# Mixing by 256-column matmuls over two banks, with two layer norm blocks on GpSimd and an earlier place for the scores

## What was changed

- The mixing writes the products with the high and the low part of the spatial weights side by side, by one 256-column matmul for each chunk, and adds the third product by a 128-column one; the chunks 0 and 1 go to `misc`, 2 and 3 to the bank of the next pair's first unit. VectorE adds the halves and the bias, in four operations.
- The mixing waits for that bank, so the fifth unit is scaled ahead of the fold. The next pair's first unit waits for the reading (`mix_read`).
- The scores of the next pair stand between the high and the remainder passes of the eighth unit, not behind it.
- The layer norm blocks 2 and 3 are made on GpSimd, in place, in the prologue; their high parts are taken in the prologue too.
- VectorE scales the seventh unit ahead of reading the mixing, and masks the next scores ahead of the product with u.
- There are ten warm-up matmuls instead of eight, and their input is set first.

```diff
-        sw_hi = sb("sw_hi", [P, KC, P], F32R)
-        sw_lo = sb("sw_lo", [P, KC, P], F32R)
+        sw_both = sb("sw_both", [P, KC, 2, P], F32R)
+        sw_hi, sw_lo = sw_both[:, :, 0, :], sw_both[:, :, 1, :]
...
+            def late_norm(n):
+
+                e = v_tok[:, n, :]
+                nc.gpsimd.tensor_scalar(e, e, ln_mv[:, n, 0:1], ln_rstd[:, n:n + 1], ALU.subtract, ALU.mult)
+                pool.drain()
+                nc.gpsimd.tensor_tensor(e, e, ln_g[:, :], ALU.mult)
+                pool.drain()
+                nc.gpsimd.tensor_tensor(e, e, ln_b[:, :], ALU.add).then_inc(ln_late, 1)
                 pool.drain()
...
+                pool.wait_ge(ln_in, l * 48 + 48)
+                pool.wait_ge(ln_scaled, l + 1)
+                for n in (2, 3):
+                    late_norm(n)
...
-            def mix(n_misc, j, l):
+            def mix(at, n_misc, j, l):
 
                 pe.wait_ge(sw_ok, l + 1)
                 pe.wait_ge(ln_ok, l * NT + NT)
                 pe.wait_ge(misc_free, n_misc + 1)
+                pe.wait_ge(bank_free[at.slot(8)], at.round(8))
                 for n in range(NT):
-                    cut = slice(n * P, (n + 1) * P)
-                    mm(misc[:, cut], yb_hi[:, j, cut], sw_hi[:, j, :], start=True, stop=False)
-                    mm(misc[:, cut], yb_hi[:, j, cut], sw_lo[:, j, :], start=False, stop=False)
-                    last = mm(misc[:, cut], yb_lo[:, j, cut], sw_hi[:, j, :], start=False, stop=True)
+                    cut, base = slice(n * P, (n + 1) * P), n % 2 * 2 * P
+                    dst = misc if n < 2 else bank[at.slot(8)]
+                    mm(dst[:, base:base + 2 * P], yb_hi[:, j, cut], sw_both[:, j, :, :].rearrange("p a t -> p (a t)"),
+                       start=True, stop=False, skip_group_check=True)
+                    last = mm(dst[:, base:base + P], yb_lo[:, j, cut], sw_hi[:, j, :], start=False, stop=True,
+                              skip_group_check=True)
                 last.then_inc(misc_done, 1)
...
-                    unit(at, 7, xh, xl)
-                    scores(h3 + 6, pairs + 1, 0)
+                    unit(at, 7, xh, xl, between=lambda: scores(h3 + 6, pairs + 1, 0))
+                    pe.wait_ge(mix_read, pairs + 1)
                     unit(pl["A"](j + 1), 0, xh, xl)
...
                 softplus_logs(l * 24)
+                ln_round(l, 2)
+                ln_round(l, 3)
                 fold_halves(l * 24)
...
                     softplus_sum(h3 + 3)
                     yc_add(heads, 0)
-                    if j == 0:
-                        layer_norm_lo(3)
+                    scaled(at, 4, S1[:, :])
                     fold_sums(heads + 1)
-                    scaled(at, 4, S1[:, :])
...
                     convolution()
-                    mixed(m0 + M_MIX, j1)
-                    split_lo(at, 9)
-
                     scaled(at, 6, S2[:, :])
                     dve.drain()
                     dve.sem_inc(u_raw, 1)
+                    mixed(at, m0 + M_MIX, j1)
+                    split_lo(at, 9)
+
                     attention_lo(h3 + 3)
+                    causal(h3 + 6)
                     with_u(pairs)
                     ya_rest()
                     scaled(at, 7, flat(gates))
                     split_lo(at, 10)
-                    causal(h3 + 6)
                     yb_rest()
...
-                def mixed(n_misc, j1):
+                def mixed(at, n_misc, j1):
 
                     dve.wait_ge(misc_done, n_misc + 1)
-                    b = sgu_bias[:, j1, :].broadcast_to([P, NT, P])
-                    tt(N0[:, :].rearrange("p (n t) -> p n t", n=NT), misc[:, :].rearrange("p (n t) -> p n t", n=NT),
-                       b, ALU.add).then_inc(misc_free, 1)
+                    halves = [(N0[:, h * 2 * P:h * 2 * P + 2 * P].rearrange("p (n t) -> p n t", n=2),
+                               src[:, :].rearrange("p (n a t) -> p n a t", n=2, a=2))
+                              for h, src in enumerate((misc, bank[at.slot(8)]))]
+                    for dst, parts in halves:
+                        tt(dst, parts[:, :, 0, :], sgu_bias[:, j1, :].broadcast_to([P, 2, P]), ALU.add)
+                    dve.drain()
+                    tt(halves[0][0], halves[0][0], halves[0][1][:, :, 1, :], ALU.add).then_inc(misc_free, 1)
+                    tt(halves[1][0], halves[1][0], halves[1][1][:, :, 1, :], ALU.add).then_inc(mix_read, 1)
```

More of the change, by code:

```diff
@@ L65 @@
 S_COLS = [(0, 512), (512, 512), (1024, 256)]
-WARM = 8
+WARM = 10
 M_P, M_PAIR, M_PAIR_LAST = 2, 5, 2
@@ L214, in build, with ln_block @@
         bank_yb, bank_sq = z[0], z[1]
+        def ln_block(n):
+            return (S0[:, :], S1[:, :], v_tok[:, 2, :], v_tok[:, 3, :])[n].rearrange("p (g c) -> p g c", g=KC)
         sv_acc = [z[0], z[1], z[2], bank[3]]
@@ L255, in build @@
         ln_chain = sem("ln_chain")
+        ln_scaled = sem("ln_scaled")
         ln_pre = sem("ln_pre")
+        ln_late = sem("ln_late")
         ln_hi = sem("ln_hi")
@@ L301, in build @@
         yb_bank_free = sem("yb_bank_free")
+        mix_read = sem("mix_read")
         silu_in = sem("silu_in")
@@ L678, in pair @@
                         unit(at, 5, xh, xl)
-                        mix(m0 + M_LAST_MIX, j, l)
+                        mix(at, m0 + M_LAST_MIX, j, l)
                         return
@@ L687, in pair @@
                     unit(at, 5, xh, xl)
-                    mix(m0 + M_MIX, j, l)
+                    mix(at, m0 + M_MIX, j, l)
                     unit(at, 6, xh, xl)
                     cumulate(h3 + 3, heads + 1)
-                    unit(at, 7, xh, xl)
-                    scores(h3 + 6, pairs + 1, 0)
+                    unit(at, 7, xh, xl, between=lambda: scores(h3 + 6, pairs + 1, 0))
+                    pe.wait_ge(mix_read, pairs + 1)
                     unit(pl["A"](j + 1), 0, xh, xl)
@@ L720, in merge @@
                         pe.wait_ge(yb_ok, l * KC + KC)
+                        pe.wait_ge(mix_read, l * PAIRS + PAIRS)
                     pe.wait_ge(yb_bank_free, l * KD + m + 1)
@@ L885, in ln_round @@
             def ln_round(l, n):
-                act.wait_ge(ln_pre, l * NT + n + 1)
-                af(yb_hi[:, :, n * P:(n + 1) * P], (S0, S1)[n % 2][:, :].rearrange("p (g c) -> p g c", g=KC),
-                   ACT.Copy).then_inc(ln_hi, 1)
+                if n < 2:
+                    act.wait_ge(ln_pre, l * 2 + n + 1)
+                else:
+                    act.wait_ge(ln_late, l * 2 + n - 1)
+                af(yb_hi[:, :, n * P:(n + 1) * P], ln_block(n), ACT.Copy).then_inc(ln_hi, 1)
             act.dma_start(par[:, :], params[0]).then_inc(par_in, 16)
@@ L1009, in pair @@
                         head_square(heads + 3, QT)
-                    if j == 0:
-                        ln_round(l, 2)
                     split_hi(at, 3)
@@ L1048, in pair @@
                     act.wait_ge(qk_nrm, heads + 4)
-                    if j == 0:
-                        ln_round(l, 3)
                     yc_half(m0 + M_E0)
@@ L1272, in k_rest @@
                 last.then_inc(k_ok, 1)
+            nc.vector.memset(N0[:, 0:P], -1.0).then_inc(warm_in, 1)
             dve.sem_inc(unit_done, RAW)
@@ L1279, in _ @@
                 dve.sem_inc(s, 1)
-            nc.vector.memset(N0[:, 0:P], -1.0).then_inc(warm_in, 1)
             nc.vector.memset(eps[:, :], EPS)
@@ L1341, in layer_norm @@
                 def layer_norm(n):
-                    e = (S0, S1)[n % 2]
-                    if n >= 2:
-                        dve.drain()
+                    e = (S0, S1)[n]
                     stt(e[:, :], v_tok[:, n, :], ln_mv[:, n, 0:1], ln_g[:, :], ALU.subtract, ALU.mult)
@@ L1351, in layer_norm_lo @@
                     dve.wait_ge(ln_hi, l * 4 + n + 1)
-                    tt(yb_lo[:, :, n * P:(n + 1) * P], (S0, S1)[n % 2][:, :].rearrange("p (g c) -> p g c", g=KC),
+                    tt(yb_lo[:, :, n * P:(n + 1) * P], ln_block(n),
                        yb_hi[:, :, n * P:(n + 1) * P].bitcast(F32), ALU.subtract).then_inc(ln_ok, 1)
@@ L1398, in _ @@
                 dve.drain()
+                dve.sem_inc(ln_scaled, 1)
                 dve.wait_ge(ln_in, l * 48 + 48)
@@ L1482, in pair @@
                         yc_add(heads, 0)
+                        scaled(at, 4, S2[:, :])
+                        dve.drain()
+                        dve.sem_inc(u_raw, 1)
                         fold_sums(heads + 1)
@@ L1485, in pair @@
                         yc_rest(heads, j, 0)
-                        scaled(at, 4, S2[:, :])
-                        dve.drain()
-                        dve.sem_inc(u_raw, 1)
                         split_lo(at, 7)
@@ L1491, in pair @@
                         fold_lo(heads + 1)
-                        mixed(m0 + M_LAST_MIX, j1)
+                        mixed(at, m0 + M_LAST_MIX, j1)
                         with_u(pairs)
@@ L1503, in pair @@
                         scaled(at, 0, gates[:, KC, :])
```

(7 more changed lines are left out.)

## What the kernel has to compute

```python
for l in range(2):
    h = rmsnorm(x, mix_norm_g[l])
    a_b, a_c, a_x, s_u, s_v, q, k, v, gates = split_cols(h @ w_in[l])
    ya = a_b * conv3(a_c * a_x)
    # spatial gating: 4 chunks of 128 tokens, 4 groups of 128 channels
    u, vn = gelu(s_u), layernorm(gelu(s_v), sgu_ln_g[l], sgu_ln_b[l])
    yb = u * (tril(sgu_w[l]) @ vn + sgu_b[l])        # per chunk and group
    # attention, 8 heads of 64: z = q k^T / 8
    # a = exp(log_sigmoid(z) + sum over later keys of log_sigmoid(-z)), strictly causal
    yc = a @ v
    merged = sum(sigmoid(gate_i + b_i) * (y_i @ w_branch_out[l][i]))
    x = x + merged @ w_o[l]
    x = x + swiglu(rmsnorm(x, ffn_norm_g[l]))
```

## The kernel as it stood

| what | value |
|---|---|
| median of 3 runs | 1646.99 us (1646.91 to 1647.17) |
| profiled execution, its span | 1646.85 us, 1645.1 us |
| TensorE busy | 1637.0 us (100%) |
| VectorE busy | 969.2 us (59%) |
| ScalarE busy | 783.1 us (48%) |
| GpSimd busy | 50.8 us (3%) |
| layer norm block 2 on VectorE (L1346, L1348) | 0.75 us each |
| one 128x512 addition on GpSimd (L413) | 1.516 us mean |

### Profiler output for the unedited kernel

One profiled execution on the slowest core, in us unless ns is written; L12 is line 12 of the kernel. 1 busy time (PEld: TensorE's weight loads), 2 busy tenths in 40 slices (PEclk: granted clock), 3 DMA queues, 4 the chain that ended last, 5 costly groups with the idle time before them and its releaser, 6 DMA issues.

```text
span 1645.1 us, 20945 instructions
## 1 busy us (share of the span) xinstructions
PE 1637.0 (100%) x7394; PEld 1360.0 (83%) x7394; DVE 969.2 (59%) x1302; ACT 783.1 (48%) x1113; POOL 50.8 (3%) x49
## 2 busy tenths in 40 slices
PE   9999999999999999999999999999999999999999
PEld 7888888888888888888888888888888888888887
DVE  6898887554554434434648988875455444344344
ACT  7788886333343223223457788763334432232231
POOL 1000000000110000000120000000001100000000
PEclk9999999999999999999999999999999999999999
DMA  5222222223323233232332222223233232322323
GB/s 194 95 71 77 77 86 74 97 89 102 102 91 101 94 99 98 94 103 89 124 120 90 77 77 77 78 77 98 93 102 102 90 102 90 102 92 100 96 95 128
DMA packets 46860, 158.15 MB, mean 96 GB/s; under 512 B 5456, under 2 KB 5712, under 8 KB 46800
## 3 DMA queue, kind: packets, MB, share of 16 engines
q1 hardware_dynamic: 46656, 157.34, 29.1%
q10 hardware_dynamic: 144, 0.03, 0.0%
HBM read 155.26 MB, written 2.10 MB: 96 GB/s over the span
## 4 chain that ended last, share of the span: by engine, by line
PE 88%; DVE 7%; ACT 3%; DVEq 1%; ACTq 1%; issue 1%
PE bank L461 26%; PE bank L462 26%; PE bank L465 26%; PE z L489 2%; PE z L563 1%; PE bank L489 1%; PE z L461 1%; PE z L465 1%; PE z L462 1%; DVE w_lo L1179 1%; DVE s_lo L1212 1%; PE misc L586 0%; PE misc L583 0%; DVE t_s L1207 0%; PE z L552 0%
## 5 line engine op out<-in xcount | busy, mean ns | idle before, releaser
L461 PE MATMUL bank<-xg_hi,w_hi 128*128 128x512 f32 x1472 | 574.5, 390 | 0.0
L462 PE MATMUL bank<-xg_lo,w_hi 128*128 128x512 f32 x1472 | 573.4, 390 | 0.0
L789 ACT ACTIVATE w_hi<-raw 128x1024 fp32r<-128x1024 f32 (+1 forms) x294 | 302.2, 1033 | 472.6 <-DMA raw<-in_w_units 472.2
L1179 DVE TENSOR_TENSOR w_lo<-raw,w_hi 128x1024 fp32r<-128x1024 f32 (+1 forms) x294 | 357.1, 1218 | 39.4 <-ACT w_hi L789 22.4
L465 PE MATMUL bank<-xg_hi,w_lo 128*128 128x512 f32 x1472 | 364.1, 389 | 0.0
L465 PEld LDWEIGHTS bank<-xg_hi,w_lo 128*128 128x128 f32 x1472 | 276.2, 188 | 57.2
L462 PEld LDWEIGHTS bank<-xg_lo,w_hi 128*128 128x128 f32 x1472 | 276.5, 188 | 56.7
L461 PEld LDWEIGHTS bank<-xg_hi,w_hi 128*128 128x128 f32 x1472 | 276.4, 188 | 56.8
L1184 DVE TENSOR_TENSOR S<-bank,rstd 128x512 f32<-128x512 f32 x152 | 104.9, 690 | 255.2 <-PE bank L465 253.6
L461 PE MATMUL bank<-mid_hi,w_hi 128*128 128x512 f32 x474 | 184.7, 390 | 0.0
L462 PE MATMUL bank<-mid_lo,w_hi 128*128 128x512 f32 x474 | 184.4, 389 | 0.0
(11 more groups left out here) (204 smaller groups left out, 1708.9 us busy)
## 6 DMA issues: line engine op xcount, KB each, us to landing
raw<-in_w_units SPq DMA_DIRECT2D x278, 512.0 KB, 3.3
raw<-in_w_units SPq DMA_DIRECT2D x20, 256.0 KB, 2.6
xT<-in_x SPq DMA_DIRECT2D x8, 256.0 KB, 6.6
out_x<-xT SPq DMA_DIRECT2D x7, 256.0 KB, 4.0
ln_g<-in_sgu_ln_g SPq DMA_DIRECT2D x2, 256.0 KB, 5.0
ln_b<-in_sgu_ln_b SPq DMA_DIRECT2D x2, 256.0 KB, 5.2
sgu_bias<-in_sgu_b SPq DMA_DIRECT2D x2, 256.0 KB, 5.7
sw_raw<-in_sgu_w SPq DMA_DIRECT2D x2, 256.0 KB, 5.8
```

The costliest lines, as they stand in the source:

```text
L461: mm(dst[:, :], wh[:, k0 + k, :], his[k], start=(k % per == 0), stop=False)
L462: mm(dst[:, :], wh[:, k0 + k, :], los[k], start=False, stop=False)
L789: af(w_hi[at.slot(c)][:, 0:kc, :], raw[at.slot(c)][:, 0:kc, :], ACT.Copy).then_inc(hi_done, 1)
L1179: tt(w[:, 0:kc, :], r[:, 0:kc, :], h[:, 0:kc, :].bitcast(F32), ALU.subtract).then_inc(lo_done, 1)
```

## Forecast, written ahead of the run

TensorE was taken to set the time, busy for 1637.0 of 1645.1 us. Cheaper mixing -3.5, the shorter wait for the fold -2 and the new wait for the bank +4 gave -1.5 us: 1645.5 us, range 1641 to 1650.

## Measured

New time over old: 1.0048, so close to no change.

The changed kernel takes 1654.98 us (median of 5, 1654.29 to 1656.37) against 1647.12 us for the kernel before beside it: a ratio of 1.0048, 95% interval 1.0036 to 1.006. The profiled execution took 1654.65 us, its span is 1652.6 us, 7.5 us longer. The page of the changed kernel shows TensorE as busy as before, in a longer span, and more work on VectorE and GpSimd.

The account below looks back on a forecast made before the run.

Parts of the forecast that it names:

- cheaper mixing: Eight mixings on TensorE: four matmuls of 256 and four of 128 columns replace twelve of 128; 0.44 us less each, 3.5 us.
- unburdened VectorE: Second pair: moving two layer norm blocks from VectorE to GpSimd wins some 2 us of TensorE's wait for the fold's remainder.
- new wait for a bank: Next pair's first unit waits for VectorE's last read of the mixing: an estimated 0.7 us, in six pairs 4 us.
- The wait at the second pair's cumulative sum: TensorE stands 1.5 us per layer, 3.0 us in all, on the fold's remainder; most of it, say 2 us, won.
- the relief of the first pair: Some 2 us that the first pair loses on VectorE, subtracted when estimating when the bank is free.
- The way to be slower that was named: VectorE's longer order makes the fold late in every pair, 1 us in six pairs: about 1653 us; chance of slower 0.18.

## Looking back

### Why the prediction was wrong

The forecast was 1645.5 us, between 1641 and 1650, by a gain from cheaper mixing and an unburdened VectorE, less a new wait for a bank. Measured were 1654.98 us against 1647.12.

- **The main cause: the layer norm on GpSimd stretched VectorE's operations ahead of the first scores.** The prediction moved two blocks of normalization from VectorE to GpSimd and gave the move a gain of 2 us and no price; that is the step that failed. In the prologue VectorE's operations with two SBUF inputs took 1.6 to 1.8 us instead of 0.7 while GpSimd combined two tensors, the split keys came at 65.50 us instead of 60.98, and TensorE stood still for 3.1 us in each layer, in front of the first scores. Behind the wait its granted clock was 0.51, the lower of its two levels (1.2 GHz), for some 3.4 us in one of the two layers. By the starts of TensorE's matmuls that is 8.4 us. Without GpSimd's work (the two blocks left unnormalized) the changed kernel took 1645.92 us, 9.1 us less (by the traces, the other 0.7 us are a shorter wait for the bank in the second layer's first pair); with the move alone in the kernel before, 1651.66 us against 1647.29.
- The cause under it is probably GpSimd's reading of SBUF: with memsets, which only write, of about the same total length (10.5 us) in place of the layer norm the changed kernel took 1645.64 us, and VectorE's operations were as short as without any work on GpSimd. That clears GpSimd's being busy and its writing; the reading was not varied by itself. The Trainium skill, "SBUF — State Buffer", section "Who interferes with whom", says that a VectorE instruction with two SBUF inputs contends with a GpSimd instruction that reads SBUF, and not with one that only writes it. For GpSimd's operations on two tensors and for the memsets the runs here agree (1.78 us beside the normalization, 0.68 beside the memsets). The same section calls the sharing an exclusive lock and says, of VectorE's two-port modes, that whichever engine issues first holds it for its whole instruction. Taken for this case too, that agrees with the trace for GpSimd's operations on two tensors; beside the one with a single tensor input, of 2.31 us, a split with two SBUF inputs kept its 1.21 us, and there the measurement decides.
- **The cheaper mixing was right.** Forecast were 0.44 us less for each of eight, 3.5 us; the first mixing of a layer went from 1.36 to 0.87 us, the others from 1.29 to 0.87, and with the matmuls behind them the starts show 3.7 us.
- **The wait at the second pair's cumulative sum was right in its place, and the gain too small.** It stood behind the pair that carried the extra blocks, and all of its 3.0 us went, where 2 were forecast; another 0.7 us ahead of the first mixing went with it. The kernel before with the move alone has no such wait either.
- **The new wait for the bank was right in its mechanism and undersized.** Forecast were 0.7 us in six pairs, 4 us; it cost 0.5 us in one and 1.1 to 1.2 us in five, 6.4 us. The forecast took the relief of the first pair, some 2 us of VectorE's time, off in all six pairs, though the others never held the extra blocks. Without GpSimd's work TensorE's idle time there was 0.2 us in the first pair of either layer and 0.9 in the others.
- **The way to be slower that was named was not the one that came.** The prediction named a fold that is late in every pair, and about 1653 us. The measured time lies near that by luck: the fold did not hold TensorE in the changed kernel. It did, by 0.5 to 0.8 us a pair, once the reading of the mixing was put ahead of the scaling of the seventh unit: 1654.67 us, no gain. The masking ahead of the product with u held ScalarE's table load and the softplus behind it; with the product first as well, those waits vanished and the kernel took 1651.95 us.

With the terms as measured, the gains are 3.7 + 3.0 + 0.7 = 7.4 us and the new wait is 6.4; so the rest of the change is worth about 1 us. The run without GpSimd's work, 1.4 us under the kernel before (ratio 0.9991, 0.9982 to 1.0001), fits that. It also lies near the forecast of 1645.5, in part by luck: the gain from the wait at the cumulative sum and the price of the wait for the bank were both put too small, and the two errors cancel. The 8.4 us of the prologue decide the sign. A version that keeps the normalization and leaves the prologue alone was not tried. An estimate: the version with the mixing read first and the product with u first took 1649.2 us at full clock, of which 6.6 are the two waits in the prologues; without these it would take some 1642.6.

### What to carry to other kernels

Work moved from VectorE to an idle GpSimd is not free: look at which of VectorE's operations run beside it, whether both engines' operations take two tensors from SBUF, and whether something critical hangs on them in that stretch. Here an engine that is busy for 4% of the span cost TensorE 8.4 us, more than all the gains of the change together, 7.4 us. And where a wait is taken out of a tuned chain, look for the next bound behind it before counting the gain: here 0.5 to 0.8 us a pair came back 18 us later, from the order of two operations.

### What the runs showed of the hardware that was not expected

- VectorE's delay follows the form of GpSimd's operation. Of VectorE's two-input operations that started while GpSimd worked on two tensors, those of 0.7 us ended some 0.55 us after GpSimd's, which is most of their own length; beside the one on a tensor and two columns of scalars they were 0.3 us longer (1.07 for 0.75) or not at all (1.21 for 1.22). GpSimd's spans are rough, so the ends are less sure than VectorE's durations.
- The same wait of 3.1 us at the same place was followed by the half clock or not. In the profile of the changed kernel the granted clock fell behind it in the first layer and stayed at 1.00 in the second; with the move to GpSimd alone it fell in both; with the mixing read first, in the second alone; with the product with u first as well, in neither. That is four of eight. The mean granted clock of single executions says the same: 1.000 in all twenty without such a wait (GpSimd's layer norm left out, or memsets in its place), 1.000 in two and 0.997 or 0.998 in eight of the ten with the product with u first.
